# GpSimd's weight sums for the wide products: one instruction of 2048 elements for four of 512

### What does this kernel compute?

```python
proj = jnp.einsum('bsd,dn->bsn', x, w_in)
qa, ka, va, oa, ia, fa, qkv_b, zb, beta_b, a_b, gate_a, gate_b = jnp.split(proj, SPLIT_POINTS, axis=-1)
ha = _mlstm_chunked(...)
ha = (ha * jax.nn.sigmoid(oa))
hb = _gated_delta_chunked(...)
hb = (hb * jax.nn.silu(zb))
y = (jax.nn.sigmoid(gate_a) * jnp.einsum('bsc,cd->bsd', ha, w_branch_a)
     + jax.nn.sigmoid(gate_b) * jnp.einsum('bsc,cd->bsd', hb, w_branch_b))
```

### Which lines change?

```diff
                 def by_rows(o, a, b):
 
-                    for k in range(4):
-                        pool(o[:, k, :], a[:, k, :], b[:, k, :], ALU.subtract, "pool_sums" if k == 3 else "pool_step")
+                    pool(o, a, b, ALU.subtract, "pool_sums")
```

### Where does the old version spend its time?

The page is one execution under the profiler, slowest core; times in us unless marked ns, Lnnn a source line. Parts: engine busy times, 40 slices in busy tenths (PEclk is TensorE's granted clock), DMA queues, the critical chain, the costliest instruction groups (busy, mean ns, idle before and its releaser), DMA issues.

```text
span 2978.8 us, 31547 instructions
## 1 busy us (share of the span) xinstructions
PE 2757.5 (93%) x12368; PEld 1547.2 (52%) x12368; DVE 1232.1 (41%) x2182; ACT 604.7 (20%) x1191; POOL 378.9 (13%) x359
## 2 busy tenths in 40 slices
PE   6998789999999998978787999999999999999998
PEld 3455554454435555433333586664445686664453
DVE  2536532222324553111111353552765444453675
ACT  1134311111111242111010113341110214430110
POOL 2100000000001000000000005664000006561000
PEclk8999889999999998988888999999999999999999
DMA  9324238999999345899999643134335432314342
GB/s 277 105 87 158 85 142 350 421 421 421 421 421 316 107 175 238 360 421 421 421 421 421 207 156 113 57 114 143 131 141 194 162 130 104 110 61 169 141 155 100
DMA packets 182658, 670.22 MB, mean 225 GB/s; under 512 B 8113, under 2 KB 18665, under 8 KB 133361
## 3 DMA queue, kind: packets, MB, share of 16 engines
q1 hardware_dynamic: 175696, 653.28, 56.7%
q0 software_dynamic: 6816, 14.94, 2.1%
HBM read 667.09 MB, written 2.90 MB: 225 GB/s over the span
## 4 chain that ended last, share of the span: by engine, by line
PE 70%; DMA 19%; DVE 6%; ACT 2%; issue 2%; POOL 0%; SPq 0%; DVEq 0%; ACTq 0%; POOLq 0%
DMA ring<-in_exp_w_up_dram 19%; PE bank L801 18%; PE bank L813 9%; PE bank L1507 9%; PE bank L1402 7%; PE bank L1567 4%; PE bank L1421 4%; PE bank L320 3%; PE bank L1022 3%; PE bank L1230 2%; PE bank L1074 1%; PE bank L961 1%; PE bank L843 1%; PE bank L983 1%; PE bank L769 1%
## 5 line engine op out<-in xcount | busy, mean ns | idle before, releaser
L813 PE MATMUL bank<-ring,arena 128*64 128x512 f32 (+1 forms) x2992 | 595.6, 642 | 94.9 <-DMA ring<-in_exp_w_up_dram 76.3
L813 PEld LDWEIGHTS bank<-ring,arena 128*64 128x64 f32 (+1 forms) x2992 | 173.7, 129 | 495.6 <-issue 411.3
L801 PE MATMUL bank<-ring,arena 128*128 128x512 f32 (+1 forms) x764 | 321.5, 581 | 1.5 <-ACT arena L457 1.5
L1507 PE MATMUL bank<-ring,arena 128*128 128x512 f32 (+1 forms) x672 | 267.1, 557 | 3.9 <-issue 3.3
L1402 PE MATMUL bank<-ring,arena 128*128 128x512 f32 x560 | 261.3, 598 | 0.0
L801 PEld LDWEIGHTS bank<-ring,arena 128*128 128x128 f32 x764 | 145.9, 193 | 167.8 <-issue 166.1
L801 PE MATMUL bank<-arena,ring 128*128 128x256 f32 x1024 | 222.7, 379 | 0.0
L3164 POOL TENSOR_TENSOR ring<-ring 128x512 f32<-128x512 f32 x160 | 213.6, 1335 | 46.3 <-PE bank L1402 34.9
L801 PEld LDWEIGHTS bank<-arena,ring 128*128 128x128 f32 x1024 | 193.6, 189 | 28.9 <-issue 0.9
L2591 DVE COPY arena<-bank 128x512 f32<-128x512 f32 x64 | 44.3, 692 | 374.2 <-PE bank L813 373.2
L1507 PEld LDWEIGHTS bank<-ring,arena 128*128 128x128 f32 x672 | 126.6, 190 | 137.7 <-issue 135.1
(11 more groups left out here) (351 smaller groups left out, 2979.2 us busy)
## 6 DMA issues: line engine op xcount, KB each, us to landing
ring<-in_exp_w_down_dram SPq DMA_DIRECT2D x64, 2048.0 KB, 19.3
ring<-in_exp_w_up_dram SPq DMA_DIRECT2D x63, 2048.0 KB, 23.7
ring<-in_exp_w_gate_dram SPq DMA_DIRECT2D x60, 2048.0 KB, 22.7
ring<-in_w_in_dram SPq DMA_DIRECT2D x42, 2048.0 KB, 7.8
ring<-in_ada_w_dram SPq DMA_DIRECT2D x24, 2048.0 KB, 11.3
ring<-in_w_ffn_up_dram SPq DMA_DIRECT2D x20, 2048.0 KB, 7.9
ring<-in_w_ffn_down_dram SPq DMA_DIRECT2D x10, 2048.0 KB, 8.1
ring<-in_w_out_dram SPq DMA_DIRECT2D x8, 2048.0 KB, 8.9
```

Of the source, the lines that this page charges most:

```text
L801: last = mm(o, lhs(k), rhs(k), start=start and k == 0, stop=stop and k == kt - 1)
L813: last = mm(U(us[c])[g * rows:(g + 1) * rows, :], lhs(k), rhs(i, c), start=(k < parts), stop=(k >= KT - parts))
L1507: last = mm(U(u)[:, 0:n], lhs(k), rhs[:, k, 0:n], start=(k == 0), stop=(k == 3))
```

### How fast was the old version?

| | |
|---|---|
| time, median of 3 runs | 2973.53 us (2972.07 to 2974.84) |
| profiled execution, its own time | 2981.11 us |
| its span | 2978.8 us |
| busy in the span: TensorE, VectorE, GpSimd | 2757.5, 1232.1, 378.9 us |
| stretch 1840 to 1900 us: TensorE, VectorE, GpSimd busy | 60.00, 36.90, 32.76 us of 60.00 |
| stretch 1900 to 1965 us: the same | 60.76, 30.85, 45.26 us of 65.00 |
| weight sums in ring buffers | 160 instructions of 128 x 512, median 1271 ns |

### What was expected?

The prediction took TensorE to bound these stretches; longer VectorE holds, 20 us a layer less TensorE's slack, leave 10 to 15, so 20 to 30 us over two layers. It took 24: 2997 us, range 2978 to 3012.

### Faster or slower?

The edit cost 0.85% of the run time.

The changed kernel takes 2997.1 us (median of 4 runs, 2993.55 to 3004.58), the kernel before 2972.93 (4 runs beside them). The ratio is 1.0085, 95% interval 1.007 to 1.0101, so the change costs 21 to 30 us. The profiled executions differ by less, 2978.8 and 2991.5 us of span, because the part ahead of the wide products, whose code is the same, happened to take 15.2 us less in the one of after (first wide product at 1798.3 us for 1813.5). So the stretch from the first wide product's matmul of the first layer to the last one of the second is compared.

The account below looks back on a forecast made before the run.

Parts of the forecast that it names:

- The main cause: Beside GpSimd's sums, a VectorE operation with both inputs in SBUF waits up to 5 us where it waited up to 1.3.
- the faster sums give nothing: In the wide products TensorE bounds and none of its few waits go to GpSimd, so faster weight sums give nothing directly.
- 8 us saved of GpSimd's time: Joining instructions saves about 0.07 us three times a subtraction, some 8 us over 40 subtractions, all off the path.
- VectorE is held for 20 us more a layer: Longer VectorE waits beside three pairs of GpSimd's sums in each layer, about 4 us more each, come to 20 us.
- TensorE's idle time, 10 to 15 us a layer: VectorE's 20 us, less 1 to 2 us of TensorE's slack at each wait, leaves 10 to 15 us a layer.
- two at the mLSTM's denominators: In the sums from 1866.57, two VectorE waits per layer, about 4 us more each.
- two at its gated heads: In the sums from 1899.64, two waits per layer behind L2784 and L2785, 4 us more each.
- one at the delta rule's start: In the sums from 1947.98, one wait per layer at L2857, 4 us more.
- The other side: VectorE let in during the long instruction: GpSimd ends earlier, TensorE's waits shrink, 2970 us; within 0.2% had 0.13.

### Why was the prediction right, and which terms were off?

**The main cause, as forecast.** The long GpSimd instructions hold VectorE. An operation with both inputs in SBUF waits until the GpSimd instruction in progress ends; a one-column operation of 0.16 us took 3.96 us and ended where GpSimd's first instruction of 4.5 us did. TensorE's order is fixed, and it waits for the results queued behind: its idle time from the first to the last wide product rose from 24.9 to 43.3 us, and its busy time for the same matmuls, slower after the gaps, from 853.5 to 863.1. The forecast was 2997 us, 2978 to 3012; measured were 2997.1 against 2972.9. That the middle was met to a tenth of a microsecond is luck, as the terms below show.

**That it is this hold and nothing else** is shown by what was taken away. With four instructions kept but GpSimd's pauses between them removed the kernel took 2972.6 us, the time of before: the length of one instruction counts, not the pauses. With 28 of the 40 sums long, and short ones only at the three pairs in each layer where VectorE has such operations on the path, it took 2972.3 us: the whole loss sits at those three places. With all sums long but the mLSTM's denominators read from PSUM it took 2987.5 us: one collision less in each layer took back about 10 of the 24 us (12 by the ratios to before, 1.0085 and 1.0044). That what VectorE reads decides was tested at this one place of the three; at the other two it is read from the trace, where the lengthened operations have both inputs in SBUF.

The Trainium skill's page "SBUF — State Buffer", section "Who interferes with whom", states this as a port pair shared by VectorE and GpSimd: an operation of VectorE with two SBUF inputs and a GpSimd instruction that reads SBUF exclude each other for a whole instruction, while one with at most one SBUF input, outside the modes that use two ports, is free. The traces agree on both: 3.96 us for the first kind, 0.16 for the second, within sums of the same length.

**That the faster sums give nothing** was right: GpSimd was busy 27.9 us less over the wide products, and none of that was on the path. The forecast of 8 us saved of GpSimd's time was too small, because an instruction of 2048 elements took 4.53 us and not four times 1.27, 5.1, as was taken.

**That VectorE is held for 20 us more a layer** was too much, and so was TensorE's idle time, 10 to 15 us a layer; it rose by 9.2. The forecast counted 4 us more at each of five operations: two at the mLSTM's denominators, two at its gated heads, one at the delta rule's start. VectorE's busy time rose by 11.7 us a layer (23.4 over both). Denominators: 5.7 us more, not 8 (two holds of 7.1 us together, where four short ones had taken 1.4), and 3.3 more idle time of TensorE. Gated heads: 4.2 us more on VectorE, not 8, since the last of the operations came after the pair of sums had ended, and 2.6 more on TensorE. Delta rule's start: 3.8 us more up to the first result that TensorE waits for, close to the 4 forecast, of which 3.3 reached TensorE; the operations behind it were held about 2 us less than before.

**The term that was left out** is TensorE's clock. After an idle gap of 2.9 us eight matmuls took 2.08 us, which take 1.05 at the higher level. Its busy time for the same matmuls rose by 9.6 us over both layers, a third of the 28.0 by which that part of the profiled run grew; since it lay between 853.5 and 855.8 us in three kernels of the same speed (the one before, the one without pauses, the one with long sums away from the three places), 7 to 10 us can be put to the change. The two errors, 24 us taken where 18.4 of idle time were found, and the clock not counted, went opposite ways, and by luck the sum came so near.

**The other side**, that VectorE might be let in during a long instruction and the time end at 2970 us, did not happen: no such operation was let in before the instruction it met had ended.

### What carries over to other kernels?

Before GpSimd instructions are joined to save their fixed cost, look for VectorE operations with two SBUF inputs in the same stretch and ask who waits for them; here 0.8 us saved per sum off the path cost 24 us on it. Keep GpSimd's instructions short at those places, or let VectorE read one input from PSUM. Joining them elsewhere cost nothing here and gained nothing either, 2972.3 us. Where TensorE's clock is lower after a gap, it pays twice: count the slower matmuls beside the gap itself.

### What did the runs show of the hardware that had not been expected?

- Halving a GpSimd instruction did not halve the loss: with two of 1024 elements the kernel took 2990.8 us. Each hold is shorter (the longest of an operation of 128 x 1024 at the gated heads 3.26 us in all for 5.42), but VectorE and GpSimd take turns, so that three of the four operations there were held where two had been.
- GpSimd's subtraction took 1.26, 2.34 and 4.51 us at best for 512, 1024 and 2048 elements: 1.08 us for every 512, and about 0.18 once.
- With no wait between them, consecutive GpSimd instructions still let VectorE in, after each one: two one-column operations in a row took 0.70 and 1.19 us beside eight instructions in a row.
